# Modulation sums of two feed-forward parts: four accumulators summed over the partitions at once, in four column groups of the TensorE array

**Trace summary.** One profiled execution on the slowest core, in us unless ns is written; L12 is line 12 of the kernel. 1 busy time (PEld: TensorE's weight loads), 2 busy tenths in 40 slices (PEclk: granted clock), 3 DMA queues, 4 the chain that ended last, 5 costly groups with the idle time before them and its releaser, 6 DMA issues.

```text
span 1466.8 us, 26588 instructions
## 1 busy us (share of the span) xinstructions
PE 1382.6 (94%) x9971; PEld 1262.4 (86%) x9971; DVE 861.6 (59%) x1635; ACT 643.6 (44%) x1171; POOL 14.9 (1%) x81
## 2 busy tenths in 40 slices
PE   5999999999999899999799987999999999899997
PEld 3988888988888799999678876999997778899996
DVE  0666666766522377777456535777775432775553
ACT  3455544454431255444455423554443231545542
POOL 4000000000000000000000000000000000000000
PEclk9999999999999999999899999999999899899998
DMA  8655536555591078879667912788797263576562
GB/s 305 191 160 157 157 103 186 158 151 165 131 300 46 27 225 260 264 216 294 192 209 223 267 49 72 229 262 263 217 294 246 91 179 98 156 218 174 158 184 87
DMA packets 400020, 270.01 MB, mean 184 GB/s; under 512 B 9914, under 2 KB 357424, under 8 KB 399936
## 3 DMA queue, kind: packets, MB, share of 16 engines
q1 hardware_dynamic: 399936, 268.83, 61.8%
HBM read 267.75 MB, written 1.05 MB: 183 GB/s over the span
## 4 chain that ended last, share of the span: by engine, by line
PE 84%; DVE 8%; ACT 3%; DMA 2%; SPq 2%; issue 2%; DVEq 0%; ACTq 0%
PE bank L743 19%; PE bank L744 18%; PE bank L745 18%; PE bank L729 6%; PE bank L797 4%; PE bank L715 2%; PE bank L695 2%; PE bank L929 1%; PE bank L920 1%; PE bank L689 1%; PE bank L928 1%; DVE w_low L1806 1%; PE bank L1176 1%; DVE h_parts L1822 1%; SPq L523 1%
## 5 line engine op out<-in xcount | busy, mean ns | idle before, releaser
L743 PE MATMUL bank<-h_parts,w_high 128*128 128x256 f32 x1824 | 552.0, 303 | 16.7 <-DVE h_parts L1822 15.0
L744 PE MATMUL bank<-h_parts,w_high 128*128 128x256 f32 x1824 | 522.7, 287 | 0.0
L745 PE MATMUL bank<-h_parts,w_low 128*128 128x256 f32 x1824 | 522.5, 286 | 0.0
L1806 DVE TENSOR_TENSOR w_low<-w_raw,w_high 128x1024 fp32r<-128x1024 f32 (+2 forms) x324 | 361.7, 1124 | 95.9 <-ACT w_high L1321 84.5
L743 PEld LDWEIGHTS bank<-h_parts,w_high 128*128 128x128 f32 x1824 | 355.1, 195 | 34.1 <-issue 23.8
L744 PEld LDWEIGHTS bank<-h_parts,w_high 128*128 128x128 f32 x1824 | 357.3, 196 | 3.6 <-issue 3.4
L745 PEld LDWEIGHTS bank<-h_parts,w_low 128*128 128x128 f32 x1824 | 356.3, 195 | 0.0
L1321 ACT ACTIVATE w_high<-w_raw 128x1024 fp32r<-128x1024 f32 (+2 forms) x324 | 313.1, 973 | 67.4 <-DMA w_raw<-in_ffn_w_out 19.4
L1313 ACT ACTIVATE evac<-bank 128x256 f32<-128x256 f32 x140 | 53.9, 385 | 221.3 <-PE bank L745 195.6
L743 PE MATMUL bank<-act_parts,w_high 128*128 128x256 f32 x528 | 150.1, 284 | 0.0
L744 PE MATMUL bank<-act_parts,w_high 128*128 128x256 f32 x528 | 148.6, 281 | 0.0
(11 more groups left out here) (347 smaller groups left out, 1550.8 us busy)
## 6 DMA issues: line engine op xcount, KB each, us to landing
ada_w<-in_ada_w SPq DMA_DIRECT2D x48, 1024.0 KB, 6.3
w_raw<-in_ffn_w_in SPq DMA_DIRECT2D x88, 512.0 KB, 3.9
w_raw<-in_w_in SPq DMA_DIRECT2D x72, 512.0 KB, 4.0
w_raw<-in_w_ffn_in SPq DMA_DIRECT2D x44, 512.0 KB, 4.0
ada_w<-in_w_ada SPq DMA_DIRECT2D x16, 1024.0 KB, 7.8
w_raw<-in_gla_w_in SPq DMA_DIRECT2D x24, 512.0 KB, 6.4
w_raw<-in_ffn_w_out SPq DMA_DIRECT2D x32, 384.0 KB, 4.1
w_raw<-in_ffn_w_out SPq DMA_DIRECT2D x32, 320.0 KB, 3.6
```

The lines of the kernel that those rows point to most:

```text
L743: pe.matmul(acc[:, 0:T], hi[:, n, :], x_parts[:, k, 0, :], start=k == 0, stop=False)
L744: pe.matmul(acc[:, 0:T], hi[:, n, :], x_parts[:, k, 1, :], start=False, stop=False)
L745: mm = pe.matmul(acc[:, 0:T], lo[:, n, :], x_parts[:, k, 0, :], start=False, stop=k == kb - 1)
L1806: dve.tensor_tensor(w_low[:, s, 0:m], w_raw[:, s, 0:m], w_high[:, s, 0:m].bitcast(F32), ALU.subtract)\
```

**Old kernel.**

| | us |
|---|---|
| median of three runs (lowest, highest) | 1469.01 (1467.98, 1469.92) |
| time of the profiled execution | 1468.46 |
| its span, first to last instruction | 1466.8 |
| part one, up phase, down phase to the last norm sum | 508.6 to 645.2, 645.2 to 715.5 |
| part two, the same | 911.3 to 1047.9, 1047.9 to 1118.2 |
| part three, the same | 1253.3 to 1386.9, 1386.9 to 1453.9 |

**Task.**

```
c_act = silu(c)
mod = c_act @ w_ada + b_ada          # 1024 -> 6*1024 for a layer, 1024 -> 2*1024 for the final norm
h = rms_norm(x) * (1 + scale) + shift
x = x + gate * (silu(h @ w_gate) * (h @ w_up)) @ w_out
```

**Patch.** Parts one and two get an accumulator for each unit in place of the single one: `acc4` is four 128x512 pieces of `big` that lie unused in these phases, and `ada_acc` is the fifth. Units 0 to 3 fill `acc4` 0 to 3, unit 4 fills `ada_acc`, and units 5 to 7, in the down phase, fill `acc4` 0 to 2 again. The sums over the partitions are taken four at a time by the new `acc_rows`: four matmuls with 32 columns of `cact` as the stationary operand, of which one is ones (a new 17th row of `cact`), and a whole accumulator, 128x512, as the moving one, each in its own column group. The first `acc_rows` stands behind piece 2 of `hidden(8)`, the second behind piece 2 of the last `output`. DVE then copies the bank (`ada_copy`, at j = 4 of the last block), PE turns it behind piece 5 (`ada_sum`), and DVE adds the bias for all units at once at j = 6 (`ada_bias`). In part two the first unit is needed within the part; it keeps its own `unit_sum` (`lone`).

PE's loops change with it: single calls of `hidden` in a loop of eight (in part two two, one, five), in place of two calls, a loop of pairs and one call; `output` has a loop of three.

```
-        cact = sb("cact", [P, 2 * KB, 47])
+        cact = sb("cact", [P, 2 * KB + 1, 47])
...
+        acc4 = big[:, 2 * KB:3 * KB, :].rearrange("p b t -> p (b t)").rearrange("p (n a) -> p n a", a=ADA)
...
-            pool.sem_inc(S("ident"), 1)
+            pool.wait_ge(S("ident"), 3)
+            pool.memset(cact[:, 2 * KB, 31:32], 1.0).then_inc(S("ident"), 1)
...
+            def acc_rows(accs, row0, mac, first=False):
+
+                pe.wait_ge(S("ada_mac"), mac)
+                for g, acc in enumerate(accs):
+                    row = row0 + g
+                    mm = pe.matmul(ADA_BANK[row_of(g), :], cact[:, 2 * KB, row:row + 32], acc, start=first, stop=True, skip_group_check=True)
+                mm.then_inc(S("ada_rows"), 1)
...
                         if unit is not None and j == 2:
-                            unit_sum(mac + KB * (unit + 1))
-
-                for i in range(2):
-                    hidden(i)
-                with pe.Fori(1, n_up) as p:
-                    hidden(2 * p, p - 1)
-                    hidden(2 * p + 1)
-                hidden(2 * n_up, n_up - 1)
+                            unit_sum(mac + KB * (unit + 1), accs=[acc4[:, 0] if lone else ada_acc])
+                        if up4 and j == 2:
+                            acc_rows([acc4[:, u] for u in range(4)], 0, mac + KB * 4, first=True)
+
+                if n_down:
+                    if lone:
+                        with pe.Fori(0, 2) as i:
+                            hidden(i)
+                        hidden(2, unit=0)
+                    with pe.Fori(3 if lone else 0, 8) as i:
+                        hidden(i)
+                    hidden(8, up4=True)
+                    with pe.Fori(9, st_f.n) as i:
+                        hidden(i)
...
-                        if unit is not None and j == 2:
-                            unit_sum(mac + KB * (unit + 1))
+                        if down4 and j == 2:
+                            acc_rows([ada_acc[:, :]] + [acc4[:, u] for u in range(3)], 4, mac + KB * 8)
+                        if down4 and j == 5:
+                            ada_sum(mac + KB * 8 + 1)
...
-                if n_down:
-                    output(0)
-                    with pe.Fori(1, st_d.n - 1) as i:
-                        output(i, unit=n_up - 1 + i)
-                    output(st_d.n - 1, last=True, unit=n_up + n_down - 1)
+                with pe.Fori(0, st_d.n - 1) as i:
+                    output(i)
+                output(st_d.n - 1, last=True, down4=n_down > 0)
...
                         if units and last and j == 6:
-                            units.bias(units.up + units.down - 1)
+                            ada_bias(units.sums + units.lone, units.lone, 8 - units.lone, units.first + units.lone + MOD_UNIT)
...
                         if units and not last:
-                            units.some(units.up + i, [j])
+                            units.some(units.up + i, [j], acc4[:, bass.ds(i, 1), :])
+                        if units and last and j == 4:
+                            ada_copy(units.sums + units.lone, units.accs + 2, "ada_rows")
...
+                    if self.down:
+                        if acc is None:
+                            acc = acc4[:, n, :] if n < 4 else ada_acc[:, :]
+                        if ks[0] == 0 and self.lone and isinstance(n, int) and n == 1:
+                            self.bias(0)
+                        if ks[0] == 0 and not isinstance(n, int):
+                            dve.wait_ge(S("ada_rows"), self.accs + 1)
+                        ada_unit(self.first + n, c0, self.mac + KB * n, ks, acc=acc)
+                        return
```

More of the change, by code:

```diff
@@ L747, in split_product, with ffn, hidden @@
                         mm.then_inc(S("gemm_done"), 1)
-            def ffn(n, st_f, st_d, mac, n_up, n_down):
+            def ffn(n, st_f, st_d, mac, n_up, n_down, lone=False):
                 m = FFN_OF[n]
                 parts_made = LOW_OF[n] * KB
-                def hidden(i, unit=None):
+                def hidden(i, unit=None, up4=False):
                     for j in range(4):
@@ L758, in hidden @@
                         if unit is not None and j == 2:
-                            unit_sum(mac + KB * (unit + 1))
-                for i in range(2):
-                    hidden(i)
-                with pe.Fori(1, n_up) as p:
-                    hidden(2 * p, p - 1)
-                    hidden(2 * p + 1)
-                hidden(2 * n_up, n_up - 1)
-                if 2 * n_up + 1 < st_f.n:
+                            unit_sum(mac + KB * (unit + 1), accs=[acc4[:, 0] if lone else ada_acc])
[11 more added lines that the diff above has]
+                        hidden(i)
+                else:
+                    for i in range(2):
+                        hidden(i)
+                    with pe.Fori(1, n_up) as p:
+                        hidden(2 * p, p - 1)
+                        hidden(2 * p + 1)
+                    hidden(2 * n_up, n_up - 1)
                     with pe.Fori(2 * n_up + 1, st_f.n) as i:
@@ L770, in ffn, with output @@
                 pe.wait_ge(S("evacuated"), st_d.block0 + 3 - 1)
-                def output(i, last=False, unit=None):
+                def output(i, last=False, down4=False):
                     for j in range(8):
@@ L1117, in _ @@
             norm_sum(4, range(KB - 2, KB))
-            ffn(4, st_f2, st_d2, MAC_FFN2, 5, 3)
+            ffn(4, st_f2, st_d2, MAC_FFN2, 5, 3, lone=True)
             pe.wait_ge(S(f"landed{LAT}"), st_lat.landed(0, 0))
@@ L1328, in _ @@
             act.wait_ge(S("ident"), 3)
-            act.activation(cact[:, :, 31], bank[2][:, 0:2 * KB], ACT.Silu).then_inc(S("c_ready"), 1)
+            act.activation(cact[:, 0:2 * KB, 31], bank[2][:, 0:2 * KB], ACT.Silu).then_inc(S("c_ready"), 1)
             act.activation(n1_cols[:, :], bank[2][:, 2 * KB:3 * KB], ACT.Copy).then_inc(S("c_ready"), 1)
@@ L1763, in _, with ada_copy @@
         def _(dve):
[L1764 to L1766 removed]
+            def ada_copy(b, used, by="ada_used"):
+                dve.wait_ge(S(by), used)
                 if b:
@@ L1769, in ada_copy, with ada_unit @@
                 dve.tensor_copy(ada_acc[:, :], ADA_BANK[:, :]).then_inc(S("ada_mac"), 1)
-            def ada_unit(u, c0, mac, ks, acc=ada_acc, sums=None):
+            def ada_unit(u, c0, mac, ks, acc=ada_acc[:, :], sums=None):
                 for k in ks:
@@ L2113, in _, with __init__, some @@
             class Units:
[L2115 to L2120, removed]
+                def __init__(self, first, up, down, c_first, mac, sums, accs=0, lone=0):
+                    self.lone = lone
+                    self.first, self.up, self.down, self.c_first, self.mac, self.sums, self.accs = first, up, down, c_first, mac, sums, accs
+                def some(self, n, ks, acc=None):
+                    c0 = 0 if isinstance(n, int) and n < self.c_first else KB
+                    if self.down:
[7 more added lines that the diff above has]
+                        return
+                    if ks[0] == 0 and n:
                         self.bias(n - 1)
-                    c0 = 0 if isinstance(n, int) and n < self.c_first else KB
                     ada_unit(self.first + n, c0, self.mac + KB * n, ks, sums=self.sums + n)
```

25 lines of the change are left out of this document (11 added, 14 removed).

**Predicted.** The prediction took PE (TensorE) time, busy for 94% of the span, as the bound. 14.07 us saved less 4.76 and 1.94 us added gave 7.37 us less, 1469.01 to 1461.6 us, range 1457.5 to 1466.5.

**After the run.** The kernel now needs 0.72% less time.

The kernel with the change took 1457.57 us (median of 4 runs, 1455.59 to 1461.08), the one before 1468.49 us on the same chip (4 runs, 1466.95 to 1469.92). The ratio is 0.9928, with an interval of 0.9908 to 0.9948: 10.6 us less, from 13.5 to 7.6. The forecast of 1461.6 us lies 4 us above the measured median, which stands 0.07 us above the lower end of the range, 1457.5. The direction came as forecast, and the size did not quite: the sum of -7.37 us would be a ratio of 0.9950, just outside the interval.

The account below looks back on a forecast made before the run.

Parts of the forecast that it names:

- the sum: Whole kernel: 14.07 us saved less 4.76 and 1.94 us added, 7.37 us less than 1469.01.
- What goes: Parts one and two lose unit sums at 0.89 us each and down-phase waits: 7.48 and 6.59 us, together 14.07.
- The second cost: Down phase: DVE's wait for a unit sum delays `low` for piece 4 and PE; 0.36 us beyond three sums.
- What comes: Parts one and two gain four `acc_rows`, 4.76 us, and two `ada_sum`, 1.94 us; copy and bias add are covered.
- The `acc_rows` price: Each `acc_rows` between products costs 1.19 us, read from `ada_half` in the GLA stage; bounds 0.96 and 4.82.
- The rule on the tiling mode: At each `acc_rows`, a tiling change drains TensorE: 0.5 us each, 2 us for four, sum 5.4; given 0.03.
- DMA takes over: Down phases of parts one and two: transfers limit, 3.6 us lost, 1465.3, or 1467.7 if nothing won there; 0.13.
- Groups in sequence: At each `acc_rows`, column groups don't run side by side: 4.82 us each, 1476.2 in all, slower; 0.03.
- nothing comes of it: Down phases win nothing through DVE address costs, or the up-phase loop starts badly: 1467 to 1470; 0.06.
- I cost them at zero: Start of the kernel: longer `cact` and a small POOL fill, in the first microseconds amid transfer waits, cost zero.
- the clock: Lower-clock stretches at the start of each part may change by a quarter, 1.3 us each way; carried as 1.5.
- more gain than the sum: Whole kernel: other small waits go too; with a clock stretch beyond 1.5 us it had 0.04, half of it faster.

Follow-up runs that it names:

- the old addresses: Kernel after with `cact` as before and the column of ones in its own tile behind all others: 1461.64 us, 0.9955.
- the version with late sums: Kernel after with each set's four accumulators summed by sixteen one-column products in a row, no copy and no turn: 1474.48 us, 1.0038.
- the best version: Kernel after with unused tiles putting `h_parts` 32 bytes and `act_parts` 64 bytes past a multiple of 128: 1445.82 us, 0.9858.

**Why the prediction was right, and where it was not.**

*What goes* was right. Part one's up phase fell by 3.26 us as worked out, and with the old addresses part one's down phase took 56.01 for 56.0 (part two's 56.44, with a small stall). The second cost that I found in the down phase, the gap at piece 4, went with the wait for the unit's sum.

*What comes* was right: 1.18 us for an `acc_rows` (1.19), 0.89 and 0.91 more for a turn at the old addresses (0.97; 0.68 to 0.83 in the kernel after, whose products are faster there), the copy and the bias add covered as said. The `acc_rows` price is the one on which the sign hung, and it was right to read it from the `ada_half` in the same surroundings: the same records in one group cost 3.74.

*The rule on the tiling mode* (the Trainium skill, TensorEngine Tiling (Array Packing), Key Properties) speaks of a drain at each change of mode. As in the earlier trace rows, the matmul behind an `acc_rows` starts 0.07 us before the group's last record ends by its modelled end, and the measured 1.18, from start to start, leaves no room for the half microsecond that a drain was estimated at. Whatever a change of mode costs here is within the steps of 0.21 and 0.22 us into the group and out of it.

*The rivals.* DMA takes over: true as a mechanism and small in size, one gap of 0.73 us in one profile, 0.18 and 0.11 in the other, none in part one there; the rival had 0.9 us for each of four outputs. Groups in sequence, and nothing comes of it: both excluded by the rows above.

*The steps that failed* are two. "`cact` gets longer by a 17th and one small fill is added on POOL ... I cost them at zero": I looked at the fill's time and not at where the longer tile puts what lies behind it. It made PE's products on `act_parts` faster in all three parts, 1.65 us by the trace. And the clock at "1.5 us on both sides of the sum" was too narrow: one stage of one profile showed 3.3, and six runs of the same kernel lie 9.7 us apart. In the profile that was compared, GLA's +3.33 hid the gains of the other stages, which is why profile and sum agree to a hundredth.

*What was luck.* The gain lies beyond the 5 to 9.5 us that had 0.74; it fell to the item of the clock or "more gain than the sum", which had 0.02 on the faster side, and it came there by an address and by the clock, not by other small waits. The sum with 1.5 us of the clock ends at 1460.1, and the prediction doesn't say from what its lower end of 1457.5 is made; that the median stands just inside it is luck.

*What stays open.* Of the 10.6 us that the ratio gives, 7.37 are the sum and 1.65 the address; the 1.6 that remain are within the interval. The comparison at equal clock has 9.0, so they go with the clock of the median runs (0.973 and 0.974 in the two sets of the new kernel, 0.972 before). Whether the new kernel tends to a higher clock or drew it by chance, the runs don't decide. Nor do they say why the version with late sums and the one with the longer tile drew lower clocks, nor what the -0.96 of the MLA stage is: it comes again in the second profile and is absent at the old addresses, but in each of these profiles the stretches at the lower clock lie on other products.

**What to carry to other kernels.**

Price a group of small products from start to start in the stream that surrounds it, taking a group of the same form and the same column groups as its measure; here that was right to 0.01 us where the mean length of a record was no guide. When an edit changes the length of a tile, list what lies behind it in memory: the pace of an engine that reads those tiles can change in stages that the edit doesn't touch. Compare two profiles stage by stage with the granted clock beside each, and don't take a sum that is met in the whole for one that is met in its terms.

**What was not expected of the hardware.**

The pace of 128x256 products changed with the start address of the moving operand. With `h_parts` at a multiple of 128 bytes they followed each other every 120.0 ns; 64 past it was 117.8, and 113.3 from the first `acc_rows` of parts one and two to the end of the up phase; 32 past it was 116.7 or 117.8. With `act_parts` it was 118.6 ns at a multiple of 128 and at 32 past, and 117.8 or 113.3 at 64 past. A pace was seen to change only behind a break in the stream. The timeline of the version with both operands 64 past, ahead of part one's `acc_rows` and behind it, shows such a change:
```profile
599.83 0.28 PE L758 MATMUL bank<-h_parts,w_low 128*128 128x256 f32 x1
...
600.89 0.28 PE L758 MATMUL bank<-h_parts,w_low 128*128 128x256 f32 x1
...
619.77 0.28 PE L757 MATMUL bank<-h_parts,w_high 128*128 128x256 f32 x1
...
620.79 0.28 PE L757 MATMUL bank<-h_parts,w_high 128*128 128x256 f32 x1
```
Nine steps are 1.06 us, 0.118 each, and then 1.02, 0.113 each.

The operand's own address is not all of it. In the version with both operands 64 past and in the best one `act_parts` lies at the same address, and only tiles ahead of it, `h_parts` among them, lie 32 bytes apart; part three's down phase takes 54.41 us in the first, with products 117.8 ns apart, and 52.38 in the second, with nine steps of the same kind in 1.02 us:
```profile
1379.81 0.28 PE L758 MATMUL bank<-act_parts,w_low 128*128 128x256 f32 x1
...
1380.83 0.28 PE L758 MATMUL bank<-act_parts,w_low 128*128 128x256 f32 x1
```
The kernel before with the same two addresses as the best version has 52.39 too. What in the chip makes an address faster, and what chooses the pace at a break, no run here shows.

Two smaller things: a 32-column product of 512 f32 elements has records 0.43 us apart when all go to one column group, while in four groups eight records pass in about 1 us; and within one kernel the time went with the mean granted clock, 1463.97 us at 0.978 to 1473.15 at 0.968 for the kernel before.
